# Compression of cached chunks: a two tap filter over even and odd chunks, three products in place of four

### What does this kernel compute?

```python
half = CMP_STRIDE * DH                                   # 16 * 64 = 1024
chunks = chunks.transpose(0, 1, 3, 4, 2, 5).reshape(B, n_chunk, 2, HKV, half)
w1h = w1.reshape(2, 2, half, CMP_HID)                    # key/value, first/second tap, 1024, 128
pe_term = jnp.einsum('cf,cfe->ce', pe.reshape(2, CMP_LEN * DH), w1) + b1
hid = jax.nn.gelu(jnp.einsum('bnchf,cfe->bnche', chunks[:, :-1], w1h[:, 0])
                  + jnp.einsum('bnchf,cfe->bnche', chunks[:, 1:], w1h[:, 1])
                  + pe_term[:, None, :])
cmp = jnp.einsum('bnche,ced->bnchd', hid, w2)
k_cmp, v_cmp = cmp[:, :, 0], cmp[:, :, 1]
```

### What was edited?

The chunk columns of `tcmp` are stored by parity, even chunks in one half and odd ones in the other. With taps A and B, even chunks e and odd chunks o, the hidden columns are A e[i] + B o[i] (even) and A o[i] + B e[i+1] (odd). The new `compress(g, c, m)` makes three products for keys (c = 0) or values (c = 1), each of 8 matmuls over both heads at once: A o, B e, and (A + B)(e + o). The even columns are the third less the other two. VectorE forms A + B and e + o (`chunk_sums`) and combines the products; ScalarE copies the second product out of PSUM and applies the gelu in place, both heads in one instruction. Several single-use semaphores were merged into three, and the waits on `hid_mm` elsewhere were renumbered to the same points of the work. Cut to its core:

```diff
-        tcmp = part(3 * TM_W + N_ZF * TOK, 4, 8, CW)
+        tcmp = part(3 * TM_W + N_ZF * TOK, 4, 8, 2, CW2)
+        sum_a, sum_b = logit[:, 0:12 * CW2], pt[:, :, :].rearrange("p a b -> p (a b)")[:, 1152:1152 + 4 * CW2]
+        pair_sum = [v[:, 2 * CW2 * j:2 * CW2 * j + 2 * CW2].rearrange("p (q n) -> p q n", q=2) for v, n in ((sum_a, 6), (sum_b, 2)) for j in range(n)]
+        w1_sum = ring[:, 0:2, 1536:2048].rearrange("p a (b n) -> p a b n", b=4)
+        late_kept, both_kept = kt[:, 0, 0:2 * CW2], kt[:, 1, 0:2 * CW2]
...
-        hid_mm, hid_ev = sig("hid_product", 8), sig("hid_kept", 8)
+        hid_mm, hid_ev = sig("hid_product", 12), sig("hid_kept", 4)
+        fir_in, late_ev, both_ev, even_ev = sig("chunk_sums_ready", 4), sig("late_product_kept", 4), sig("hid_odd_ready", 4), sig("hid_even_ready", 4)
...
-            return tcmp[:, :, :, a:a + 16]
+            return tcmp[:, :, :, :, a // 2:a // 2 + 8]
...
                     n_hid = CW - 1 if g else C_PE + 1
-                    for q in range(4):
-                        if g == 0 and q % 2 == 0:
-                            act.wait_ge(peb_ev.sem, peb_ev.after(l, q // 2 + 1))
-                        act.wait_ge(hid_mm.sem, hid_mm.after(l, 4 * g + q + 1))
-                        A.activation(hid[:, q, 0:n_hid], bank(q % 2, 0, n_hid), ACT.Gelu_apprx_tanh, bias=pe_b[:, q // 2:q // 2 + 1]).then_inc(hid_ev.sem, 1)
-                        if q == 0:
+                    n2 = 2 * ((n_hid + 1) // 2)
+                    for c in range(2):
+                        act.wait_ge(hid_mm.sem, hid_mm.after(l, 6 * g + 3 * c + 2))
+                        if c:
+                            act.wait_ge(both_ev.sem, both_ev.after(l, 2 * g + 1))
+                        A.copy(late_kept[:, 0:n2], bank(1 - c, 0, n2)).then_inc(late_ev.sem, 1)
+                        act.wait_ge(even_ev.sem, even_ev.after(l, 2 * g + c + 1))
+                        if g == 0:
+                            act.wait_ge(peb_ev.sem, peb_ev.after(l, c + 1))
+                        A.activation(hid[:, 2 * c:2 * c + 2, 0:n_hid], hid[:, 2 * c:2 * c + 2, 0:n_hid], ACT.Gelu_apprx_tanh, bias=pe_b[:, c:c + 1]).then_inc(hid_ev.sem, 1)
+                        if c == 0:
...
-                    V.tensor_copy(cmp_cols(t), bank(b).rearrange("p (f n j) -> p f j n", f=4, n=16)).then_inc(t_ev.sem, 1)
+                    V.tensor_copy(cmp_cols(t), bank(b).rearrange("p (f n h j) -> p f j h n", f=4, n=8, h=2)).then_inc(t_ev.sem, 1)
...
+                    m = (C_PE + 2 if g == 0 else CW) // 2
+
+                    def chunk_sums(c):
+
+                        if c == 0:
+                            dve.wait_ge(k_scores.sem, k_scores.after(l, 5 * g + 5))
+                            if g:
+                                dve.wait_ge(hid_mm.sem, hid_mm.after(l, 6))
+                        else:
+                            dve.wait_ge(hid_mm.sem, hid_mm.after(l, 6 * g + 3))
+                        dve.wait_ge(w_rdy[2 + c].sem, w_rdy[2 + c].after(l, w_count(f"cmp{c}")))
+                        w1 = ring[:, 2 + c].rearrange("p (h a b n) -> p h a b n", h=2, a=2, b=4)
+                        V.tensor_tensor(w1_sum, w1[:, 0], w1[:, 1], ALU.add)
+                        for a, b, v in ((0, 6, sum_a), (6, 8, sum_b)):
+                            last = V.tensor_tensor(v.rearrange("p (j q n) -> p q j n", q=2, n=CW2)[:, :, :, 0:m], tcmp[:, 2 * c:2 * c + 2, a:b, 0, 0:m], tcmp[:, 2 * c:2 * c + 2, a:b, 1, 0:m], ALU.add)
+                        last.then_inc(fir_in.sem, 1)
+
+                    chunk_sums(0)
...
-                    if g == 0:
-                        for c in range(2):
-                            dve.wait_ge(hid_mm.sem, hid_mm.after(l, 2 * c + 1))
-                            V.tensor_scalar(pe_b[:, c:c + 1], bank(0, C_PE, 1), prmc[:, R_B1 + c:R_B1 + c + 1], None, ALU.add).then_inc(peb_ev.sem, 1)
+                    for c in range(2):
+                        early = bank(3 * c, 0, 2 * m).rearrange("p (q n) -> p q n", q=2)
+                        late = late_kept[:, 0:2 * m].rearrange("p (q n) -> p q n", q=2)
+                        hid2 = hid[:, 2 * c:2 * c + 2]
+                        dve.wait_ge(late_ev.sem, late_ev.after(l, 2 * g + c + 1))
+                        if c:
+                            dve.wait_ge(even_ev.sem, even_ev.after(l, 2 * g + 1))
+                        V.tensor_tensor(hid2[:, :, 1:2 * m - 2:2], early[:, :, 0:m - 1], late[:, :, 1:m], ALU.add)
+                        V.tensor_tensor(both_kept[:, 0:2 * m], bank(3 * c, 0, 2 * m), late_kept[:, 0:2 * m], ALU.add).then_inc(both_ev.sem, 1)
+                        if c == 0:
+                            chunk_sums(1)
+                        dve.wait_ge(hid_mm.sem, hid_mm.after(l, 6 * g + 3 * c + 3))
+                        dve.wait_ge(both_ev.sem, both_ev.after(l, 2 * g + c + 1))
+                        V.tensor_tensor(hid2[:, :, 0:2 * m - 1:2], bank(2 - c, 0, 2 * m).rearrange("p (q n) -> p q n", q=2),
+                                        both_kept[:, 0:2 * m].rearrange("p (q n) -> p q n", q=2), ALU.subtract).then_inc(even_ev.sem, 1)
+                        if g == 0:
+                            dve.wait_ge(even_ev.sem, even_ev.after(l, 2 * g + c + 1))
+                            V.tensor_scalar(pe_b[:, c:c + 1], hid[:, 2 * c, C_PE:C_PE + 1], prmc[:, R_B1 + c:R_B1 + c + 1], None, ALU.add).then_inc(peb_ev.sem, 1)
...
-                def compress(g, q, n):
-
-                    c = q // 2
-                    if g == 0 and q % 2 == 0:
-                        w_wait(l, f"cmp{c}")
-                    if q >= 2:
-                        pe.wait_ge(hid_ev.sem, hid_ev.after(l, 4 * g + q - 1))
-                    for half in range(2):
-                        for j in range(8):
-                            last = mm(bank(q % 2, 0, n), w1[c][:, 8 * half + j], tcmp[:, q, j, half:half + n], half + j == 0, half + j == 8)
+                def compress(g, c, m):
+
+                    w_wait(l, f"cmp{c}")
+                    if c:
+                        pe.wait_ge(late_ev.sem, late_ev.after(l, 2 * g + 1))
+                    for j in range(8):
+                        last = mm(bank(3 * c, 0, 2 * m), w1[c][:, j], tcmp[:, 2 * c:2 * c + 2, j, 1, 0:m], j == 0, j == 7)
+                    last.then_inc(hid_mm.sem, 1)
+                    if c:
+                        pe.wait_ge(both_ev.sem, both_ev.after(l, 2 * g + 1))
+                    for j in range(8):
+                        last = mm(bank(1 - c, 0, 2 * m), w1[c][:, 8 + j], tcmp[:, 2 * c:2 * c + 2, j, 0, 0:m], j == 0, j == 7)
+                    last.then_inc(hid_mm.sem, 1)
+                    pe.wait_ge(fir_in.sem, fir_in.after(l, 2 * g + c + 1))
+                    for j in range(8):
+                        last = mm(bank(2 - c, 0, 2 * m), w1_sum[:, j // 4, j % 4], pair_sum[j][:, :, 0:m], j == 0, j == 7)
                     last.then_inc(hid_mm.sem, 1)
...
-                    for q in range(4):
-                        compress(g, q, n_hid)
-                    pe.wait_ge(hid_ev.sem, hid_ev.after(l, 4 * g + 4))
+                    for c in range(2):
+                        compress(g, c, (C_PE + 2 if g == 0 else CW) // 2)
```

More of the change, by code:

```diff
@@ L129 @@
 C_PE, C_PRM, CW = 256, 258, 274
+CW2 = CW // 2
 KV_UNITS = 12
@@ L317, in part @@
             v = arena[:, a:a + n]
-            names = "abcd"[:len(shape)]
+            names = "abcde"[:len(shape)]
             if len(shape) == 1:
@@ L435, in build @@
         kv_rdy = [sig(f"kv_{s}", 16 * sum(KV_DMAS[s::2])) for s in range(2)]
-        pc_mm, pc_sub, pc_exp, pc_prob = sig("pcmp_scores", 1), sig("pcmp_less_max", 1), sig("pcmp_exp", 1), sig("pcmp_prob", 1)
-        pc_t, pc_pt = sig("pcmp_transposed", 1), sig("pcmp_pt_kept", 1)
+        dve_done, act_done, pe_done = sig("softmax_steps_dve", 5), sig("softmax_steps_act", 6), sig("softmax_steps_pe", 4)
+        pc_sub, pc_prob, dd_max, dd_prob, dd_ptd = [Sig(dve_done.sem, 5, i) for i in range(5)]
+        pc_exp, pc_pt, dd_exp, dd_pta, dd_o, dd_y = [Sig(act_done.sem, 6, i) for i in range(6)]
+        pc_mm, pc_t, dd_pt, dd_ot = [Sig(pe_done.sem, 4, i) for i in range(4)]
         sc_mm, biased, expd = sig("scores", NU), sig("biased", NU), sig("exp_ready", NU)
@@ L443, in build @@
         dkt_a, dkt_d = sig("dil_kt_kept_a", DIL_STEPS), sig("dil_kt_kept_d", DIL_STEPS)
[L444 to L447, removed]
+        dd_pv = sig("dil_pv", DB, DB)
         mg_mm, mg_d = sig("merge_product", 4, 4), sig("merged", 4)
@@ L560, in kv_free @@
                     elif k == 6:
-                        sp.wait_ge(hid_mm.sem, hid_mm.after(l, 8))
+                        sp.wait_ge(hid_mm.sem, hid_mm.after(l, 12))
                         sp.sem_inc(sp_steps, 1)
@@ L649, in gate_unit @@
                     if i < 2:
-                        sp.wait_ge(hid_mm.sem, hid_mm.after(l, 6 + 2 * i))
+                        sp.wait_ge(hid_mm.sem, hid_mm.after(l, 9 + 3 * i))
```

(10 more changed lines are left out.)

### What did one profiled run look like?

The page is one execution under the profiler, slowest core; times in us unless marked ns, Lnnn a source line. Parts: engine busy times, 40 slices in busy tenths (PEclk is TensorE's granted clock), DMA queues, the critical chain, the costliest instruction groups (busy, mean ns, idle before and its releaser), DMA issues.

```text
span 1478.2 us, 23538 instructions
## 1 busy us (share of the span) xinstructions
PE 1395.5 (94%) x8962; PEld 1124.7 (76%) x8962; DVE 358.5 (24%) x931; ACT 307.9 (21%) x811; POOL 159.1 (11%) x268
## 2 busy tenths in 40 slices
PE   7999988999999999999989998899999999999995
PEld 4677766777769977777977777677776798777785
DVE  1222132335413311000222222423442241110003
ACT  1112242243310311000121223423431021110003
POOL 2100425000000000000301123320000010000000
PEclk9999999999999999999999999899999999999997
DMA  9997535596653766566956655457757547556640
GB/s 281 258 249 200 182 98 132 157 314 218 213 196 142 229 213 238 182 215 201 243 156 185 178 153 161 129 168 256 239 182 236 202 135 263 187 184 234 204 157 33
DMA packets 212771, 288.37 MB, mean 195 GB/s; under 512 B 14186, under 2 KB 201788, under 8 KB 211388
## 3 DMA queue, kind: packets, MB, share of 16 engines
q1 hardware_dynamic: 193573, 190.25, 42.5%
q10 hardware_dynamic: 9047, 71.53, 13.0%
q0 software_dynamic: 10048, 25.19, 6.4%
HBM read 277.03 MB, written 72.49 MB: 236 GB/s over the span
## 4 chain that ended last, share of the span: by engine, by line
PE 85%; DMA 5%; DVE 4%; SPq 2%; issue 2%; ACT 2%; ACTq 0%; DVEq 0%
PE psum L1645 77%; PE psum L1649 8%; DMA toep_scratch<-arena 3%; DMA w_ring<-in_w_in 1%; DMA yT<-in_cache_nsa_kv 1%; DMA w<-in_cmp_w 1%; SPq L577 1%; DVE pt L1502 0%; SPq L552 0%; SPq L532 0%; DVE logit L1393 0%; ACT xT L1212 0%; DVE logit L1558 0%; DVE arena L1601 0%; DVE logit L1374 0%
## 5 line engine op out<-in xcount | busy, mean ns | idle before, releaser
L1645 PE MATMUL psum<-arena,w_ring 128*128 128x144 f32 (+3 forms) x3584 | 679.5, 352 | 4.0 <-DVE arena L1622 2.3
L1645 PEld LDWEIGHTS psum<-arena,w_ring 128*128 128x128 f32 x3584 | 577.5, 190 | 106.7 <-issue 6.5
L1645 PE MATMUL psum<-xT,w_ring 128*128 128x288 f32 (+1 forms) x1472 | 362.4, 399 | 6.8 <-DMA w_ring<-in_w_in 3.8
L1645 PEld LDWEIGHTS psum<-xT,w_ring 128*128 128x128 f32 x1472 | 264.4, 190 | 80.8 <-issue 10.5
L1622 DVE TENSOR_TENSOR arena<-arena 128x288 f32 x64 | 29.3, 458 | 195.9 <-ACT arena L1224 195.9
L1224 ACT ACTIVATE arena<-psum 128x288 f32<-128x288 f32 x64 | 26.3, 412 | 193.3 <-PE psum L1645 193.3
L1649 PE MATMUL psum<-ident,regrouped 128*128 128x128 f32 x364 | 56.9, 288 | 2.5 <-ACT regrouped L944 1.8
L891 POOL TENSOR_TENSOR arena<-arena 128x144 f32<-128x144 f32 x24 | 11.7, 489 | 441.0 <-DVE arena L1617 439.9
L1649 PEld LDWEIGHTS psum<-ident,regrouped 128*128 128x128 f32 x364 | 45.1, 149 | 8.0 <-issue 3.3
L1626 DVE SCALAR_TENSOR_TENSOR arena<-arena,psum 128x288 f32<-128x288 f32 x12 | 4.9, 451 | 183.7 <-PE psum L1645 183.7
L1305 DVE COPY arena<-psum 128x512 f32<-128x512 f32 x58 | 39.9, 690 | 33.4 <-PE psum L1649 31.8
(11 more groups left out here) (252 smaller groups left out, 1151.7 us busy)
## 6 DMA issues: line engine op xcount, KB each, us to landing
w_ring<-in_w_ff SPq DMA_DIRECT2D x64, 1024.0 KB, 5.4
w_ring<-in_w_in SPq DMA_DIRECT2D x44, 1024.0 KB, 7.0
out<-in_cache_dil_w ACTq DMA_DIRECT2D x8, 1984.0 KB
w_ring<-in_w_o SPq DMA_DIRECT2D x8, 1024.0 KB, 7.5
out<-in_cache_nsa_win ACTq DMA_DIRECT2D x8, 992.0 KB
pages<-in_cache_nsa_kv POOLq DMA_DIRECT2D x32, 192.0 KB, 4.0
pages<-in_cache_nsa_kv SPq DMA_DIRECT2D x32, 192.0 KB, 5.0
arena<-in_cache_dil_w SPq DMA_DIRECT2D x46, 128.0 KB, 4.8
```

Of the source, the lines that this page charges most:

```text
L1645: return T.matmul(out, w, x, start=start, stop=stop, **kw)
```

### How long did it take before?

| what | value |
|---|---|
| time, median of three runs | 1478.39 us (1478.23 to 1479.69) |
| span of the profiled execution | 1478.2 us |
| PE (TensorE matmul) busy | 1395.5 us, 94% of the span |
| DVE (VectorE) busy | 358.5 us, 24% |
| ACT (ScalarE) busy | 307.9 us, 21% |
| POOL (GpSimd) busy | 159.1 us, 11% |
| chain that ended last, by engine | PE 85%, DMA 5%, DVE 4%, SP's queue 2%, issue 2%, ACT 2% |
| DMA | 288.37 MB, mean 195 GB/s |

### What was expected?

TensorE was taken to bound the kernel where the change acts. Removed matmuls take off 28.4 us, longer tails give back 4, so 24 us less; with 2 us left for transfers, 1456 us, 8 in 10 between 1450 and 1464.

### Did it help?

Change in run time: -1.3%.

The changed kernel took 1460.3 us (median of four runs, 1455.45 to 1465.95) beside 1479.04 us of the kernel before (four runs, 1478.23 to 1480.74): ratio 0.9867, 95% interval 0.9827 to 0.9907. Its four times were 1455.5, 1465.1, 1466.0 and 1455.5 us, two levels 10 us apart; the profile was taken on the lower one, with a span of 1453.8 us, 24.4 us under the span before.

What follows compares the result with a forecast made beforehand.

Steps and rivals of the forecast that it cites:

- removed matmuls: TensorE in the compression: 48 matmuls a group instead of 64, 6.9 and 7.3 us less, 28.4 us in both layers.
- longer tail: Between each group's last product and `w2`: about 1.7 us in group 0, 1.4 in group 1, giving back 4 us in all.
- 2 us left for transfers: Allowance of 2 us in the sum for transfers that have less time to hide once the compressions are shorter.
- VectorE's sums hide: `chunk_sums` adds 3088 elements in about 3.8 us, behind the first two products' 7 us of TensorE; no wait expected.
- Copies into the chunks' tile: Copies into `tcmp`: same number of elements, no change expected; the slow case had 0.4 us more for each of 66 copies.
- What follows moves along: Work behind each compression, the 6.6 us page load too, starts by the compression's end and should move earlier with it.

### Why was the prediction right, and what it left out?

The forecast was 1456 us: 28.4 us off for the removed matmuls, 4 us back for a longer tail, and 2 us left for transfers. The main cause of the measured outcome is that the compression makes 48 matmuls a group instead of 64 at the same price each, while TensorE is what the kernel waits for. Taking a quarter of the compression's matmuls out of the old kernel, with nothing else changed, shortened its four compressions from 117.86 to 89.23 us, 28.6 us, and brought the kernel to 1452.6 us; putting the fourth product back into the new kernel, with its new layout kept, brought it back to 1480.3 us beside 1479.6.

- **Matmuls removed, 28.4 us.** Priced from the old rows, 0.438 and 0.461 us for each matmul at full clock. In the changed kernel the stretch from the first product to the end of the last one is 21.15 us for 28.02 in the first group of a layer and 22.44 us for 29.77 in the second, 28.4 us less in the two layers together. The 29.5 us that the forecast took for the second group came from a window that began 0.24 us late; it lowered both sides of the difference alike, and the sum did not suffer. The old kernel with a quarter of these matmuls left out measured 28.6 us. The price per column held: 64 matmuls of 256 and 258 columns took 28.05 us, 64 of 257 columns 28.02 us.
- **VectorE's sums hide.** They were put at 3.8 us against 7 us of products. They took 3.5 us (168.88 to 172.39 us), slightly less than priced, and in the first group they were ready 3.3 to 3.4 us before TensorE needed them; no gap stands between products in either profile of the changed kernel.
- **The tail, 4 us given back.** Expected 1.7 and 1.4 us between the last product and the matmuls with `w2`, for 0.56; measured 1.58 and 1.32 us for 0.56 and 0.58. That is 1.02 + 0.74 us a layer, 3.5 us in both. Subtraction 0.43 us, bias column 0.21 us and a gelu of 0.72 us for one of 0.47 us make it up. The four compressions came to 24.87 us less (117.86 to 92.99).
- **Copies into the chunks' tile.** They were expected unchanged. The 58 on VectorE took 690 ns each before and after; the 8 on ScalarE took 617 ns for 588, 0.2 us over the whole kernel, which the forecast had not told. With the new layout and the old four products the kernel's time did not differ measurably from that of the kernel before (ratio 1.0017, 0.9987 to 1.0047).
- **What follows moves along.** The page load of 6.6 us between the two groups, expected to start earlier with the end of the compression, began at 217.38 us for 223.06, where that compression ended 6.4 us earlier. All the rest of the span was 1360.3 us before and 1360.8 and 1360.9 us in two profiles of the changed kernel. The 2 us left for transfers were the term that was over-sized: 0.5 us is the net of everything outside the compressions. Its parts differ by up to 4.5 us between two executions of the same kernel, so no run shows whether transfers took any of it.

What the forecast had not told is the spread. It names one time and fits the lower of two levels; the first median lies 4.3 us over it because two of four runs were late, and with a third late one it would have been near 1465 us, outside the 1450 to 1464 us that the forecast gave. That it stayed inside was luck in part. Of ten runs of the changed kernel seven lie between 1452.5 and 1455.9 us, where the sum puts it, and three at 1464 to 1466 us; the six later ones, with one late run, had a median of 1454.6 us. The kernel before has late runs as well (three of 21 at 1485 to 1488 us). In the one profile that fell on a late execution, of the variant with four products, TensorE waited 18.3 us for a block of the input weights at 65 us, before any instruction that the change touches, and the compression itself took its usual 28.6 us. That the changed kernel's own late runs have that cause is not shown, since no profile fell on one. What the record has of them is their mean granted clock, 0.980 to 0.983 for 0.984 to 0.989 in the seven others, which agrees with a TensorE that stood still somewhere but does not say where. Whether the change makes late runs more frequent stays open too: 3 of 10 with the change and 3 of 21 without it are too few to say, and the variant with four products, which has the new layout but no sums, had 4 of 10 over 1484 us. The layout is thus not ruled out as a cause of more late runs.

### What carries over to other kernels?

Where one engine is busy without a gap and another idles beside it, a filter identity that trades one product in four for additions pays almost in full (here 24.9 of 28.4 us): price it as the removed matmuls at the measured price of a column, less what the recombination adds behind the last product. Put the additions where two products stand in front of their use, and keep the last step (here subtraction, bias, gelu) short, as it alone is on the path. Read the gain from the stretch that changed, and take several runs before the last half per cent is believed: two medians of this kernel lie 5.7 us apart.

### What did the runs show of the hardware?

- The price of a float32 matmul did not depend on its columns lying in one run or in two: 28.05 us for 64 matmuls of two runs of 128 or 129 columns, 28.02 us for 64 of one run of 257.
- ScalarE's copy of 512 float32 elements from PSUM took 617 to 621 ns in the three profiles where the output falls in runs of 8 elements, and 588 and 590 ns in the two where it falls in runs of 16. VectorE's copy of the same shape took 689 to 690 ns in all five.
- From 57.0 to 83.3 us DMA moved 216 to 258 GB/s in all five profiles, and there one block of the input weights landed at 83.3 us in one execution, where TensorE could go on at 66.5 and 67.2 us in two others. The wait then cost more than itself: the granted clock averaged 0.86 in the stretch behind it, and its 64 matmul records took 18.4 us, for 16.0 us in another execution.
